# GpSimd adds the experts' result rows to the residual, two tiles ahead of the norm

**Profiler page.** One profiled execution on the slowest core, in us unless ns is written; L12 is line 12 of the kernel. 1 busy time (PEld: TensorE's weight loads), 2 busy tenths in 40 slices (PEclk: granted clock), 3 DMA queues, 4 the chain that ended last, 5 costly groups with the idle time before them and its releaser, 6 DMA issues.

```text
span 2128.1 us, 25379 instructions
## 1 busy us (share of the span) xinstructions
PE 1681.8 (79%) x8325; PEld 776.7 (36%) x8326; DVE 485.5 (23%) x1022; ACT 337.1 (16%) x665; POOL 120.6 (6%) x147
## 2 busy tenths in 40 slices
PE   5988778688966788888977569999758897877782
PEld 2433333345442443333332234444423333332331
DVE  1679344321140101000000142122401100000003
ACT  3022244222110011101110120001111011111011
POOL 0012000121110000000000100001110000000001
PEclk8999888798977999999999879999879999999997
DMA  9951596687027597999999940200478999999995
GB/s 353 416 182 71 181 335 237 210 267 287 1 113 310 218 407 298 420 420 423 421 423 422 363 160 0 79 0 2 198 285 344 365 416 420 424 423 421 423 421 197
DMA packets 144963, 604.27 MB, mean 284 GB/s; under 512 B 15951, under 2 KB 18288, under 8 KB 128361
## 3 DMA queue, kind: packets, MB, share of 16 engines
q1 hardware_dynamic: 113648, 522.55, 61.8%
q10 hardware_dynamic: 21025, 46.17, 5.7%
q0 software_dynamic: 10208, 34.48, 4.5%
HBM read 551.57 MB, written 52.01 MB: 284 GB/s over the span
## 4 chain that ended last, share of the span: by engine, by line
PE 59%; DMA 18%; DVE 10%; issue 7%; ACT 3%; SPq 1%; POOL 1%; ACTq 0%; DVEq 0%; POOLq 0%
PE ps L921 17%; PE ps L934 9%; PE ps L1046 8%; DMA ring<-in_w_down_dram 8%; DMA ring<-in_w_gate_up_dram 5%; PE ps L588 5%; PE ps L659 3%; PE ps L688 2%; PE ps L965 2%; DVE W L1537 1%; PE ps L977 1%; PE ps L783 1%; DMA ring<-in_w_ada_dram 1%; PE ps L533 1%; PE ps L509 1%
## 5 line engine op out<-in xcount | busy, mean ns | idle before, releaser
L921 PE MATMUL ps<-ring,W 128*64 128x512 f32 x2048 | 480.7, 618 | 70.8 <-issue 41.9
L921 PEld LDWEIGHTS ps<-ring,W 128*64 128x64 f32 x2048 | 178.6, 142 | 361.8 <-issue 360.1
L934 PE MATMUL ps<-ring,W 128*64 128x512 f32 x1024 | 237.2, 604 | 53.2 <-DVE W L1860 41.5
L1071 ACT ACTIVATE W<-ps 128x512 f32<-128x512 f32 (+3 forms) x244 | 138.1, 579 | 802.5 <-PE ps L934 339.6
L1854 DVE TENSOR_TENSOR W<-W,ps 128x256 f32<-128x256 f32 x64 | 27.0, 421 | 783.4 <-ACT W L1388 783.4
L1046 PE MATMUL ps<-hT,ring 128*128 128x512 f32 x384 | 168.0, 597 | 0.0
L934 PEld LDWEIGHTS ps<-ring,W 128*64 128x64 f32 x1024 | 81.9, 138 | 167.4 <-issue 167.4
L1046 PEld LDWEIGHTS ps<-hT,ring 128*128 128x128 f32 x384 | 72.8, 191 | 94.5 <-issue 94.5
L688 PE MATMUL ps<-ring,hT 128*128 128x512 f32 x192 | 88.7, 618 | 1.9 <-DVE W L1552 1.9
L1537 DVE SCALAR_TENSOR_TENSOR W<-W,prm 128x512 f32<-128x512 f32 x116 | 85.2, 802 | 0.0
L943 PE MATMUL ps<-C,W 128*128 128x128 f32 x256 | 46.6, 308 | 40.5 <-DMA W<-x_rows 40.5
(11 more groups left out here) (311 smaller groups left out, 1384.5 us busy)
## 6 DMA issues: line engine op xcount, KB each, us to landing
ring<-in_w_gate_up_dram SPq DMA_DIRECT2D x128, 2048.0 KB, 18.0
ring<-in_w_down_dram SPq DMA_DIRECT2D x64, 2048.0 KB, 18.8
ring<-in_w_ada_dram SPq DMA_DIRECT2D x24, 2048.0 KB, 9.1
x_rows<-X ACTq DMA_DIRECT2D x1, 18944.0 KB, 70.9
ring<-in_cache_k_dram SPq DMA_DIRECT2D x64, 256.0 KB, 3.2
W<-x_rows SPq DMA_DIRECT2D x32, 512.0 KB, 17.1
x_rows<-W ACTq DMA_DIRECT2D x128, 128.0 KB, 6.9
ring<-in_cache_v_dram POOLq DMA_DIRECT2D x48, 256.0 KB, 5.3
```

Source lines behind the costliest of these rows:

```text
L921: x = mm(ps[CAP * z:CAP * z + CAP, 2 + j, :], xt[:, k, :], at[:, :, 256 * z:256 * z + 256], start=(k == 0), stop=(k == KD - 1))
L934: x = mm(ps[CAP * z:CAP * z + CAP, 5 + j, :], ht[:, k % 2, CAP * (k // 2):CAP * (k // 2) + CAP], ring[:, 3 * j + 2, at:at + 512], start=(k ...
L1071: return fn(out, src, ACT.Copy, **k)
```

**Old kernel.**

| what | value |
|---|---|
| median of 3 runs | 2130.27 us (2123.22 to 2137.07) |
| the profiled execution's span | 2128.1 us |
| busy share: PE, DVE, ACT, POOL | 79%, 23%, 16%, 6% |
| 128x1024 on DVE: L1868, L1869, L1870 | 1.28, 1.22, 1.22 us |
| 128x1024 on DVE: norm L1875 and L1876 | 0.15 and 0.75 us |
| sample's modulation on DVE, L1888 and L1889 | 0.42 and 0.42 us |
| 128x1024 on ACT: weight L1405, square L1410, its sum, root L1115 | 1.13, 1.06, 0.19, 0.29 us |
| first table load for the root on ACT | 1.28 us |
| first sum behind layer 0 (L1870) starts | 1220.53 us |

**Computes.**

```python
y = jax.ops.segment_sum(yp[dest] * w_sorted[:, None], tok_sorted, num_segments=n)
...
xp = xp + g2p[:, None, :] * hier_moe(hp, *moe_prm)
xs = xs + g2s[:, None, :] * hier_moe(hs, *moe_prm)
# the next layer begins with
hp = modulate(xp, norm_mix_g[l], sh1p, sc1p)   # rmsnorm(x) * (1 + scale) + shift
```

**Change tried.** VectorE's `combine` stops after the gate and signals `y_mul`. GpSimd adds each gated tile to `X` in `y_adds`, which stands behind its gathers. In layer 0, ScalarE and VectorE run `combine` two tiles ahead of `norm_tile` in place of one.

```diff
-                         gate2_ev=4, y_w1=NT, y_add=NT)
+                         gate2_ev=4, y_w1=NT, y_mul=NT, y_add=NT)
...
             combine(0, 0)          # on ScalarE and, alike, on VectorE
+            combine(0, 1)
             for j in range(NT):
-                if j + 1 < NT:
-                    combine(0, j + 1)
+                if j + 2 < NT:
+                    combine(0, j + 2)
                 norm_tile(j)
...
                 link(stt(out=ya, in0=yb, scalar=wts[0:r, 1, i:i + 1], in1=ya, op0=ALU.mult, op1=ALU.add))
-                link(tt(ya, ya, w(W_G2, D) if i < LS else tflat[0:NS, 0:D], ALU.mult))
-                tt(xv, xv, ya, ALU.add).then_inc(L["y_add"], 1)
+                tt(ya, ya, w(W_G2, D) if i < LS else tflat[0:NS, 0:D], ALU.mult).then_inc(L["y_mul"], 1)
...
+            def y_adds(l):         # GpSimd
+                for j, i in enumerate(in_turn):
+                    xv = X[0:rows(i), i, :]
+                    layer_wait(pool, l, "y_mul", j + 1)
+                    g.tensor_tensor(xv, xv, y_pair(i, 0), ALU.add).then_inc(L["y_add"], 1)
...
             ffn(0, 6)
+            y_adds(0)
             meet(pool, 7)
             out_add(1)
             ffn(1, 8)
+            y_adds(1)
```

More of the change, by code:

```diff
@@ L1865, in combine @@
                 i, r = in_turn[j], rows(in_turn[j])
-                ya, yb, xv = y_pair(i, 0), y_pair(i, 1), X[0:rows(in_turn[j]), in_turn[j], :]
+                ya, yb = y_pair(i, 0), y_pair(i, 1)
                 layer_wait(dve, l, "y_w1", j + 1)
                 link(stt(out=ya, in0=yb, scalar=wts[0:r, 1, i:i + 1], in1=ya, op0=ALU.mult, op1=ALU.add))
-                link(tt(ya, ya, w(W_G2, D) if i < LS else tflat[0:NS, 0:D], ALU.mult))
-                tt(xv, xv, ya, ALU.add).then_inc(L["y_add"], 1)
+                tt(ya, ya, w(W_G2, D) if i < LS else tflat[0:NS, 0:D], ALU.mult).then_inc(L["y_mul"], 1)
             def norm_tile(j):
```

**Outcome.** The kernel now needs 0.51% more time.

The changed kernel is slower: 2141.10 us (2129.02 to 2158.05, 20 runs) against 2132.97 us (2120.57 to 2141.09, 20 runs). The ratio is 1.0051, 95% interval 1.0027 to 1.0075, so about 11 us of 2133 (the two medians lie 8.13 us apart, the two means 10.54 us). The measured time lies outside the range given, by 2 us.

The account below looks back on a forecast made before the run. Chains of small dependent steps, not a busy engine, were taken to bound both places. Layer 1's gain of 0 to 0.5 us and layer 0's 1243.8 against 1243.86 us summed to close to nothing: 2131 us, range 2123 to 2139.

Parts of the forecast that it names:

- a 1024-wide add takes 2.4 to 2.5 us on GpSimd: GpSimd's moved sums: a 128x1024 add should cost 2.4 to 2.5 us, judged from 1.267 us for 128x512.
- the first sum has to wait for the last gather: Behind layer 0: GpSimd issues ten gathers first, so the first sum starts about 1225.5 us, where VectorE started it at 1220.53.
- five sums back to back on GpSimd: Tail behind layer 1: 2112.5 + 5 x 2.47 = 2124.9 us against 2125.03 before; worth 0 to 0.5 us.
- the chain that was reckoned: Layer 0: late first sum, root, ScalarE's weighting, VectorE's combines, last sum and norm, ending at 1243.8 us against 1243.86.
- The strongest way to the other side: GpSimd's 1024-wide add at 2.2 us: 3 us saved, 2127 us; slowed beside VectorE to 3.4 us: tail alone loses 4.6.
- the time would stay within 1%: Whole kernel: within 1% was given chance 0.95, faster by over 1% 0.02, slower by over 1% 0.03.

**Why the prediction was wrong.**

The kernel got slower by 0.51% (interval 0.27% to 0.75%), about 11 us; a time of 2131 us, range 2123 to 2139, had been forecast, and 2141.1 us was measured. Some 2 us of that miss is the base: the forecast started from three runs with a median of 2130.27 us, and over 20 runs the kernel before has 2132.97 us. The other 8 us, between the two medians, are the change's.

The main cause: while a GpSimd add that reads SBUF runs, a VectorE instruction with two SBUF inputs waits, and so does the norm's tensor-scalar; and in the changed kernel four of the five adds that began while VectorE combined two rows waited for it in turn. There VectorE's combining instructions (the weighted sum of the two rows and the multiplication by the gate) took 3.25 to 3.49 us where an add held them in place of 1.22 to 1.28 us, the norm's scaling 2.86 us in place of 0.75 us, and GpSimd's held adds 3.3 us in place of 2.35 us. That lengthened the stage behind layer 0, from GpSimd's first gather of result rows to the next projection's first matmul, from 40.24 to 46.86 us, and the tail behind layer 1, from the first gather to the end, from 28.49 to 34.82 us. With one of VectorE's two inputs taken in the tail from PSUM, where TensorE's results land (stale values in place of the gate and of the weighted first row), and nothing else changed there, both engines ran at full length side by side and the tail was 27.24 us. With four useless adds on GpSimd put beside the old kernel's tail, nobody waiting for them, it was 34.85 us; with four memsets, which read nothing, 28.17 us. With memsets of nearly the adds' length in place of the sums behind both layers, and the same waits, the stage was 40.75 us and the tail 27.07 us.

The page SBUF — State Buffer of the Trainium skill, section Who interferes with whom, says that a VectorE instruction with two SBUF inputs contends with a GpSimd instruction that reads SBUF, but not with one that only writes it, and that the contention is for an exclusive lock. The trace agrees: a combining instruction took 3.25 to 3.49 us where an add held it, and 1.22 to 1.29 us beside a memset. The section also says that tensor-scalar can enter modes that use two ports, and that VectorE in such a mode contends with GpSimd. The norm at 1.45 us beside a memset fits that; the mode itself is in no trace here.

Point by point:

- That a 1024-wide add takes 2.4 to 2.5 us on GpSimd was nearly right for an add that nothing holds: 2.34 to 2.37 us.
- That the first sum has to wait for the last gather was right. It came 13.7 us behind the first gather, where 12.9 had been reckoned: the ninth of the ten gathers was held too, 2.01 us in place of 0.99 us.
- The tail was reckoned as five sums back to back on GpSimd, with a VectorE that finishes early: a gain of 0 to 0.5 us. That was wrong: +6.33 us. What failed is the tacit step that VectorE and GpSimd keep their own lengths when they run side by side. VectorE didn't finish early: its last gate multiplication ended at 2142.22 us and released the last sum, and the last two sums began 4.48 us apart in place of the 2.47 us reckoned. The sum of five adds back to back was sound as such; with VectorE's second input from PSUM the tail came out 1.25 us shorter than before, a little better than forecast.
- Layer 0's stage was reckoned link by link to no change (the norm of the last tile 0.06 us sooner). That was wrong by the same step: +6.62 us. The chain didn't run through the sums and ScalarE, as reckoned, but through VectorE alone, from 1235.18 to 1256.57 us, with three norms and two combining instructions held. With memsets of nearly the same length in place of the sums the stage was 40.75 us, 0.51 us over the old one, so the chain that was reckoned was about right without the blocking. The order had no share in the loss: alone, with the sums on VectorE, it gave 40.32 us, and with the sums on GpSimd, one tile ahead in place of two, the stage was 47.76 us.
- The strongest way to the other side had the right symptom at less than half its price. It let GpSimd's add slow to 3.4 us beside VectorE (3.3 us was measured) and charged 4.6 us, in the tail alone. It did not let VectorE wait in return, and it left layer 0 out.
- That the time would stay within 1% came true, but not because the change cost nothing: the two places are 69 us of 2128 us, and a loss of 13 us there, nearly a fifth, is 0.6% of the whole.

Why the two met so often shows in the timeline behind layer 0. VectorE's gate multiplication releases the add, and VectorE's next instruction but one is the norm of an earlier tile. The add started at 1247.45 us and the norm at 1247.48 us, 0.03 us behind it, and so it waited out the whole add. This happened three times on the chain.

What stays open: the stretch between the two stages took 842.60 to 847.12 us over the seven traces whose experts saw the same rows, so that the 2.26 us that the changed kernel seems to recover there can't be put down to the change. What decides which engine goes first when both begin at nearly the same time is open too. A combine that began 0.05 us ahead of an add waited for it (3.49 us); one that began 0.16 us ahead kept its 1.27 us, and the add took 3.31 us.

**What to carry to other kernels.**

Before a two-input elementwise instruction is moved from VectorE to GpSimd, look at what VectorE runs meanwhile. Where that had two SBUF inputs, or was the norm's tensor-scalar, the engines took turns here: the moved work still cost VectorE its time, and at GpSimd's slower rate (2.35 us for 1.22 us). It overlapped where one of VectorE's inputs came from PSUM, and, but for the norm, where GpSimd only wrote. A time per instruction taken from a stretch where one engine was idle is no price for the same instruction beside the other.

**What the runs showed that was not expected.**

- An issue of an indirect DMA on GpSimd is held by VectorE's two-input instruction as well. It took 2.00 to 2.01 us in place of 0.99 us when such an instruction had begun 0.14 to 0.15 us ahead of it, in three places. A shorter overlap costs less: the sixth gather behind layer 1 of the kernel before began at 2106.03 us, 0.29 us before the end of VectorE's first combine, and took 1.16 us. At an overlap of 0.25 us the sixth gather took 1.13 us where that combine had two SBUF inputs (behind layer 0, with memsets in place of the sums), and 0.99 us where it read one of them from PSUM.
- A VectorE instruction can let two adds pass. With the sums on GpSimd and the old order, one tile ahead of the norm, one combine took 5.01 us, 2119.30 to 2124.31 us, across the end of one add and the whole of the next.
- Useless work off the critical path cost about as much as the useful move: four adds that nobody waited for, beside the old kernel's tail, lengthened it by 6.36 us.
